# The first four experts' dots, gelu and v products between query halves 9 and 10, and the ring order that goes with it

## The edit

The query halves from 10 on, with their scores, their copies and exp(1), stand behind the first batch of four slots on TensorE and ScalarE; exp(0) stands after the copy of score 8. On VectorE `best(1)` stands behind the first batch. The product ALPHA * h that opens the two PSUM banks and its diagonal come earlier. The ring is reordered: slots 8 to 11 take the buffers of slots 0 to 3, slots 12 to 15 take the four buffers that held query weights, slots 16 to 19 take those of slots 4 to 7, and from slot 20 on each slot takes the buffer of the slot twelve before it.

```diff
--- before.py
+++ after.py
@@ -1629,6 +1629,7 @@
     end_of = {b.stop - 1: n for n, b in enumerate(batches)}
     HALF_SLOT = K // 2 - 1
     AHEAD, BEST = 4, 8
+    FIRST_BATCH_AT, EXP_AT = 10, 9
     with Phase(nc, "peer") as ph:
         W, KEYS = k["w_query"], k["keys"]
         WD, WO = k["w_delta"], (k["w_out"], k["w_out_late"][:])
@@ -1656,13 +1657,17 @@
         pair_cf, pair_eq = ph.sb("pair_cf", [P, AHEAD]), ph.sb("pair_eq", [P, AHEAD, BEST])
         eighths_i, eighths = ph.sb("eighths_int", [P, BEST], I32), ph.sb("eighths", [P, BEST])
         HID, GEL, ACTV = ph.sb("hid", [P, SLOTS]), ph.sb("gelu", [P, SLOTS]), ph.sb("act", [P, SLOTS])
-        own_rows = [(WO[1][:, 2 * r:2 * r + 2].rearrange("p b c -> p (b c)"), 0) for r in range(2)]
-        own_rows += [(gates[:], 0), (norm1.rearrange("p i c -> p (i c)"), 0)]
-
-        shared = [(k["rows"][r], 0 if i < 4 else 2 * (i - 4) + 10) for i, r in enumerate((6, 7, 2, 3, 0, 1, 4, 5))]
-        ROWS = [r for r, _ in own_rows + shared]
-        after_query = [q for _, q in own_rows + shared]
-        RING = len(ROWS)
+        own_rows = [WO[1][:, 2 * r:2 * r + 2].rearrange("p b c -> p (b c)") for r in range(2)]
+        own_rows += [gates[:], norm1.rearrange("p i c -> p (i c)")]
+
+        ROWS = own_rows + [k["rows"][r] for r in (6, 7, 2, 3, 0, 1, 4, 5)]
+        FREE, RING = 8, len(ROWS)
+        order = list(range(4)) + list(range(FREE, RING)) + list(range(4, FREE))
+        rows_of = [s if s < FREE else order[(s - FREE) % RING] for s in range(SLOTS)]
+        row = lambda s: ROWS[rows_of[s]]
+        fill_of = [rows_of[:s].count(r) + 1 for s, r in enumerate(rows_of)]
+        before = [max((t for t in range(s) if rows_of[t] == r), default=None) for s, r in enumerate(rows_of)]
+        after_query = {s: 2 * (r - FREE) + 10 for s, r in enumerate(rows_of) if fill_of[s] == 1 and r >= FREE}
         DIAG = [ph.sb(f"diag{r}", [P, P]) for r in range(DIAGS)]
         gain, bias, OUT = MB, mT[:].rearrange("p h t -> p (h t)"), MA
         norm2_row = W[0][0:1, :]
@@ -1711,18 +1716,18 @@
                     pool.wait_ge(sig["idx_soon"], s + 1)
                 elif s == AHEAD or s and s % K == 0:
                     pool.wait_ge(sig["idx"], s // K + 1)
-                if s >= RING:
-                    pool.wait_ge(sig["v_used"], s - RING + 1)
-                elif after_query[s]:
+                if before[s] is not None:
+                    pool.wait_ge(sig["v_used"], before[s] + 1)
+                elif s in after_query:
                     pool.wait_ge(sig["q_raw"], after_query[s])
-                nc.gpsimd.indirect_dma_start(ROWS[s % RING], None, io["peer_uv"],
-                                             bass.IndirectOffsetOnAxis(ap=(SOON if s < AHEAD else IDX)[:, s:s + 1], axis=0)).then_inc(rows_in[s % RING], 16)
+                nc.gpsimd.indirect_dma_start(row(s), None, io["peer_uv"],
+                                             bass.IndirectOffsetOnAxis(ap=(SOON if s < AHEAD else IDX)[:, s:s + 1], axis=0)).then_inc(rows_in[rows_of[s]], 16)
             pool.wait_ge(sig["idx_late"], 4)
             for i, s in enumerate(LATE_SLOTS):
-                pool.wait_ge(sig["v_used"], s - RING + 1)
-                nc.gpsimd.indirect_dma_start(ROWS[s % RING][:, 0:D], None, uv_of(D),
-                                             bass.IndirectOffsetOnAxis(ap=LATE[:, i:i + 1], axis=0)).then_inc(rows_in[s % RING], 16)
-            first, last = (ROWS[s % RING] for s in LATE_SLOTS)
+                pool.wait_ge(sig["v_used"], before[s] + 1)
+                nc.gpsimd.indirect_dma_start(row(s)[:, 0:D], None, uv_of(D),
+                                             bass.IndirectOffsetOnAxis(ap=LATE[:, i:i + 1], axis=0)).then_inc(rows_in[rows_of[s]], 16)
+            first, last = (row(s) for s in LATE_SLOTS)
             nc.gpsimd.indirect_dma_start(first[:, D:], None, uv_of(D), bass.IndirectOffsetOnAxis(ap=LATE[:, 2:3], axis=0)).then_inc(late_in[0], 16)
             for i in range(NH):
                 nc.gpsimd.indirect_dma_start(last[:, D + i * 512:D + (i + 1) * 512], None, uv_of(512),
@@ -1816,15 +1821,11 @@
                 pe.wait_ge(sig["h1"], i + 1)
                 turn(i, k["h1"]).then_inc(sig["h_turned"], 1)
             query(2)
-            for n in range(3, NQ):
+            for n in range(3, FIRST_BATCH_AT):
                 query(n)
                 scores(n - 1)
-            scores(NQ - 1)
-            pe.wait_ge(sig["alpha"], 1)
-            for c in range(NH):
-                nc.tensor.matmul(ACC[:, c, :], ALPHAS[:], half(k["h1"], c), start=True, stop=False)
             def weigh(s, c):
-                return nc.tensor.matmul(ACC[:, c, :], DIAG[s % DIAGS][:], ROWS[s % RING][:, D + c * 512:D + (c + 1) * 512], start=False, stop=s == SLOTS - 1)
+                return nc.tensor.matmul(ACC[:, c, :], DIAG[s % DIAGS][:], row(s)[:, D + c * 512:D + (c + 1) * 512], start=False, stop=s == SLOTS - 1)
 
             def widen(i):
                 if i == 0:
@@ -1833,14 +1834,23 @@
                     pe.wait_ge(sig["norm2"], i - 1)
                 mm(TP[:, i % 2, :], k["ones"][0:1, :], norm2_row[:, i * 512:(i + 1) * 512], start=True, stop=True).then_inc(sig["norm2_raw"], 1)
 
+            pe.wait_ge(sig["alpha"], 1)
+            pe.wait_ge(sig["hT"], NH)
+            for c in range(NH):
+                nc.tensor.matmul(ACC[:, c, :], ALPHAS[:], half(k["h1"], c), start=True, stop=False)
             for s in range(SLOTS - 1):
+                if s == SIZES[0]:
+                    for n in range(FIRST_BATCH_AT, NQ):
+                        query(n)
+                        scores(n - 1)
+                    scores(NQ - 1)
                 if s in range(WIDEN_AT, WIDEN_AT + 4 * NH, 2):
                     widen((s - WIDEN_AT) // 2)
                 pe.wait_ge(sig["diag"], s + 1)
                 if s in LATE_SLOTS:
                     pe.wait_ge(late_in[0], 16)
                 else:
-                    pe.wait_ge(rows_in[s % RING], 16 * (s // RING + 1))
+                    pe.wait_ge(rows_in[rows_of[s]], 16 * fill_of[s])
                 for c in range(NH):
                     last = weigh(s, c)
                 last.then_inc(sig["v_used"], 1)
@@ -1901,15 +1911,20 @@
             for i in range(NH):
                 act.wait_ge(sig["h_turned"], i + 1)
                 nc.scalar.copy(hT[:, 4 * i:4 * i + 4, :], TP[:, i].rearrange("p (b t) -> p b t", t=OWN)).then_inc(sig["hT"], 1)
+            nc.scalar.activation(ALPHAS[:], k["ident"][:], ACT.Copy, scale=ALPHA).then_inc(sig["alpha"], 1)
             take_query(2)
-            for n in range(3, NQ):
+            for n in range(3, FIRST_BATCH_AT):
                 take_query(n)
                 take_scores(n - 1)
-            take_scores(NQ - 1)
-            nc.scalar.activation(ALPHAS[:], k["ident"][:], ACT.Copy, scale=ALPHA).then_inc(sig["alpha"], 1)
-            exp(0)
-            exp(1)
+                if n == EXP_AT:
+                    exp(0)
             for b, mine in enumerate(batches):
+                if b == 1:
+                    for n in range(FIRST_BATCH_AT, NQ):
+                        take_query(n)
+                        take_scores(n - 1)
+                    take_scores(NQ - 1)
+                    exp(1)
                 if mine.start % K == K // 2 and mine.start // K + 2 < HEADS:
                     exp(mine.start // K + 2)
                 act.wait_ge(sig["dot"], mine.stop)
@@ -2006,8 +2021,8 @@
                         ts(LATE[:, 2 + i:3 + i], at, scale, base, ALU.mult, ALU.add).then_inc(sig["idx_late"], 1)
 
             def dot(s):
-                u = ROWS[s % RING][:, 0:D]
-                dve.wait_ge(rows_in[s % RING], 16 * (s // RING + 1))
+                u = row(s)[:, 0:D]
+                dve.wait_ge(rows_in[rows_of[s]], 16 * fill_of[s])
                 stt(out=u, in0=u, scalar=1.0, in1=k["h1"][:], op0=ALU.mult, op1=ALU.mult, accum_out=HID[:, s:s + 1]).then_inc(sig["dot"], 1)
 
             def activate(b):
@@ -2056,12 +2071,13 @@
             ch.step(scaled(1))
             shifted(1).then_inc(sig["h1"], 1)
             best(0)
-            best(1)
             dve.wait_ge(sig["h1"], NH)
             for s in range(SLOTS):
                 dot(s)
                 if s in end_of:
                     activate(end_of[s])
+                if s == SIZES[0] - 1:
+                    best(1)
                 if s % K == HALF_SLOT and s // K + 2 < HEADS:
                     best(s // K + 2)
             dve.wait_ge(sig["norm2"], 2 * NH)
```

## What the kernel has to compute

```python
q = einsum('td,dq->tq', xt, wq).reshape(n_tok, 8, 256)        # 8 heads, two halves of 128
s1 = einsum('thc,hnc->thn', q[..., :128], sub_k1)             # 128 keys per half
s2 = einsum('thc,hnc->thn', q[..., 128:], sub_k2)
v1, i1 = top_k(s1, 16); v2, i2 = top_k(s2, 16)
score, ci = top_k(all pairs v1 + v2, 16)                      # 16 experts per head and token
idx = ia * 128 + ib; gate = softmax(score)
hid = einsum('thkd,td->thk', u_tab[idx], x)                   # the "dots"
act = gelu(hid) * gate
out = einsum('thk,thkd->td', act, v_tab[idx])                 # the "v products"
h = layer_norm(ALPHA * h + out)
```

## Baseline

| what | before |
|---|---|
| time, median of 3 runs | 921.42 us (920.54 to 924.34) |
| profiled execution, time | 920.74 us |
| its span, slowest core (5) | 919.0 us (cores: 910.2 to 919.0) |
| PE busy | 769.8 us (84%) |
| DVE busy | 586.9 us (64%) |
| ACT busy | 280.7 us (31%) |
| gathers (software DMA queue) | 134.23 MB, 42.8% of the 16 DMA engines' span |
| DMA share and rate, 700 to 800 us | 0.99, 341 GB/s |
| one load of a ScalarE function table (exp or gelu) | 1.28 us |

### Profiler output for the unedited kernel

The page is one execution under the profiler, slowest core; times in us unless marked ns, Lnnn a source line. Parts: engine busy times, 40 slices in busy tenths (PEclk is TensorE's granted clock), DMA queues, the critical chain, the costliest instruction groups (busy, mean ns, idle before and its releaser), DMA issues. The chain is left out here.

```text
span 919.0 us, 13632 instructions; the slowest of 8 cores (910.2 to 919.0 us)
## 1 busy us (share of the span) xinstructions
PE 769.8 (84%) x5121; PEld 548.7 (60%) x5121; DVE 586.9 (64%) x1283; ACT 280.7 (31%) x583; POOL 316.1 (34%) x315
## 2 busy tenths in 40 slices
PE   5999999999979979999899988766686667676685
PEld 4889999999968768888645953222232222232231
DVE  7637787789866767877634847656646473834444
ACT  5543445522237723322201141212221121211012
POOL 6623243210000077787200325444232423244330
PEclk9999999999999999999999999999887988789889
DMA  8106323332398845543075989999999999999995
GB/s 250 35 11 133 68 59 77 77 54 92 53 301 241 246 77 148 171 142 126 25 240 173 340 277 330 341 338 342 336 336 338 343 340 331 349 332 347 331 349 175
DMA packets 69400, 199.18 MB, mean 217 GB/s; under 512 B 32805, under 2 KB 39477, under 8 KB 53080
## 3 DMA queue, kind: packets, MB, share of 16 engines
q0 software_dynamic: 18736, 134.23, 42.8%
q1 hardware_dynamic: 41768, 61.87, 24.0%
q10 hardware_dynamic: 8832, 2.23, 1.3%
HBM read 192.75 MB, written 5.55 MB: 216 GB/s over the span
## 5 line engine op out<-in xcount | busy, mean ns | idle before, releaser
L1827 PE MATMUL peer_mx<-kT,peer_diag 128*128 128x512 f32 x168 | 88.8, 680 | 39.7 <-ACT peer_diag L1923 38.0
L1827 PE MATMUL peer_mx<-vT,peer_diag 128*128 128x512 f32 x168 | 88.4, 675 | 32.5 <-ACT peer_diag L1923 32.5
L1827 PEld LDWEIGHTS peer_mx<-kT,peer_diag 128*128 128x128 f32 x168 | 35.4, 216 | 91.5 <-ACT peer_diag L1923 46.5
L1827 PEld LDWEIGHTS peer_mx<-vT,peer_diag 128*128 128x128 f32 x168 | 35.3, 216 | 84.0 <-ACT peer_diag L1923 42.0
L2011 DVE SCALAR_TENSOR_TENSOR vT<-vT,h_own 128x1024 f32<-128x1024 f32 x42 | 51.1, 1225 | 50.7 <-DMA vT<-in_peer_uv,peer_idx 50.6
L1916 ACT ACTIVATE peer_gelu<-peer_hid 128x4 f32<-128x4 f32 (+2 forms) x36 | 7.4, 205 | 249.0 <-DVE vT L2011 88.3
L2011 DVE SCALAR_TENSOR_TENSOR kT<-kT,h_own 128x1024 f32<-128x1024 f32 x42 | 51.0, 1224 | 47.7 <-DMA kT<-in_peer_uv,peer_idx 46.4
L1827 PE MATMUL peer_mx<-w_out_late,peer_diag 128*128 128x512 f32 x88 | 51.7, 741 | 32.9 <-ACT peer_diag L1923 32.9
L1718 POOL DMA_INDIRECT vT<-in_peer_uv,peer_idx x42 | 49.4, 1176 | 82.9 <-PE peer_mx L1827 65.3
L655 PE MATMUL kv_m<-hT_hi,wh 128*128 128x272 f32 (+1 forms) x336 | 74.6, 326 | 0.0
L655 PE MATMUL kv_m<-hT_hi,wl 128*128 128x272 f32 (+1 forms) x336 | 73.0, 322 | 0.0
(11 more groups left out here) (451 smaller groups left out, 1605.7 us busy)
## 6 DMA issues: line engine op xcount, KB each, us to landing
own_wg<-in_w_gates SPq DMA_DIRECT2D x24, 512.0 KB, 9.3
w_kv<-in_w_kv SPq DMA_DIRECT2D x15, 512.0 KB, 4.8
kT<-in_x SPq DMA_DIRECT2D x8, 512.0 KB, 9.1
vT<-in_w_branches SPq DMA_DIRECT2D x8, 512.0 KB, 4.9
w_query<-in_w_query SPq DMA_DIRECT2D x4, 1024.0 KB, 9.7
w_own<-in_w_own SPq DMA_DIRECT2D x7, 512.0 KB, 6.6
a_skewed<-room ACTq DMA_DIRECT2D x8, 272.0 KB, 4.0
delta_blocks<-a_skewed SPq DMA_DIRECT2D x34, 64.0 KB, 2.4
```

The source lines that it names most:

```text
L1827: return nc.tensor.matmul(ACC[:, c, :], DIAG[s % DIAGS][:], ROWS[s % RING][:, D + c * 512:D + (c + 1) * 512], start=False, stop=s == SLOTS ...
```

## Measured

Run time stayed within half a per cent, up by 0.32%.

| | before | after |
|---|---|---|
| time, median of 20 executions each, taken together | 925.03 us | 927.19 us |
| ratio after to before, 95% interval | | 1.0032 (1.0016 to 1.0047) |
| profiled execution, time | 920.74 us | 920.48 us |
| span of its slowest core | 919.0 us (core 5) | 918.8 us (core 3) |
| gather 17 issued after gather 1, median of 8 cores | 45.8 us | 51.5 us |

The change makes the kernel slower by 0.32%, about 3 us (1.5 to 4.3). Only executions in which no die ran at a lower clock enter the ratio, while the medians in the table are over all 20. Both medians of this comparison lie above the three executions shown ahead of the prediction: the kernel before has 925.03 us here against 921.42 us there, so 3.6 of the 5.8 us between 921.42 and 927.19 us are none of the change's doing.

A forecast was written before the change was run, and what follows sets the result against it. The prediction took the expert gathers to bound the end: the old hole moves, a second debt arises, and the sum is -1.4 to +1.9 us, close to nothing. It forecast 920.8 us, range 917.3 to 924.5.

The forecast's parts named there:

- The gathers bound the stretch: From about 508 us on, 128 expert gathers of about 3.07 us each set the end; only DMA standstill can be won.
- The hole of 3.9 us between 542 and 546 us: Before the change, DMA engines lose about 3.9 us with edges because the thirteenth gather waits for the first v product.
- gather 21 starts to move at 571.0 us: Comparison point without the change: the queue reaches this gather at 546.4 + 8 x 3.07 = 571.0 us.
- the sum of -1.4 to +1.9 us: Net effect claimed at the start of gather 21, after against before: -1.4 to +1.9 us, hence close to nothing.
- The hole moves to the first refill: With eight gathers issued, the queue dries near 530.1 us and data move near 533.5; a hole of 1.7 to 3.5 us.
- VectorE waits for the second gelu: VectorE waits until about 551 to 552.6 us, then starts the 9.5 us third top-16 search, done by 554 before.
- The forecast of 920.8 us: Predicted kernel time, range 917.3 to 924.5 us; within 0.5% had chance 0.85.
- The other side: VectorE's wait opens second and third holes, TensorE at lower clock after idling: 924.5 us; slower by over 0.5% had 0.09.

## Afterwards

### Why the prediction of no change was wrong

Gathers are counted from 1, one for each slot, and a hole is the time in which the DMA engines are short of work around the issue of a gather, as the median of eight cores.

The main cause, outright: the four slots of the second batch, and on VectorE the third top-16 search behind them, now wait until query halves 10 to 15, exp(1) and two table loads are through. Gathers 17 and 21 are therefore issued 5.7 and 6.0 us later after the first gather than before, the gather stream runs dry twice (holes of 2.35 and 2.6 us against 0.55 and 0.3 before), and the kernel takes 0.32% (0.16 to 0.47%), about 3 us, more. With exp(1) moved behind the second batch the ratio to the kernel before was 0.9999 (0.9984 to 1.0013); with four more table loads in front of the second gelu it was 1.0106 (1.0086 to 1.0125).

Point by point:

- *The gathers bound the stretch, and only holes in their stream count.* Right. Four more table loads, 6.0 us on the chain to gather 17, cost 6.8 us with about 2.3 of uncertainty. The sizes agree only roughly: two kernels with 4.7 and 4.8 us of idle DMA time in this stretch (with exp(1) put beside exp(2) and the third search moved ahead of the second gelu product, and with the search moved alone) had ratios of 0.9994 and 1.0024.
- *The hole of 3.9 us between 542 and 546 us is what the kernel before loses, so that without the change gather 21 starts to move at 571.0 us.* This step failed, and it is the term of the sum that was mis-sized. It was read from one core, the slowest. The hole at gather 13 is 4.0 us there, but over the eight cores its median is 1.25 us: 2.9 to 4.0 us on cores 3, 5 and 6, 0.6 to 1.3 us on the other five. On core 5 TensorE's first eight matmuls took 5.35 us after 2.31 us of idleness; on core 7, after the same 2.31 us, they took 3.70. That core 5 had the longest span, by 0.3 us over two others, didn't make its hole typical: core 3, with a hole of 2.9 us, had the shortest span of all, 910.2 us. With a hole 2.7 us shorter, the kernel before starts moving gather 21 2.7 us earlier than the 571.0 us that the sum compared with, and the sum of -1.4 to +1.9 us becomes +1.3 to +4.6 us. That range holds the measured 3 us. The issue times say the same: gather 13 came 40.7 us after gather 1 on core 5 and 38.45 us in the median. This is an estimate from one profiled execution; no run was made to test this term alone.
- *The hole moves to the first refill and is 1.7 to 3.5 us long.* It moved, but was smaller: 0.9 us at gather 9. The refill came sooner than thought, 2.26 us after the first product on core 7 and not 3.9 us, as the matmuls took 3.70 and not 5.35 us. The holes at gathers 9 and 13 together are 1.55 us after and 1.6 us before, medians added, so the early products win nothing there; eight gathers instead of twelve are queued when they start.
- *VectorE waits for the second gelu until 551 to 552.6 us, the third search follows, and gather 21 begins to move between 569.6 and 572.9 us.* Right to within about 1 us. On core 7 the gelu was done at 550.4 us and this gather was issued at 569.73, and some 2 us pass until data move.
- *The forecast of 920.8 us.* It lies 0.6 us below the 921.42 us of the kernel before, while the middle of the sum is 0.25 us above; nothing in the sum gives the difference.
- *The other side: this VectorE wait opens more holes, with TensorE at its lower clock after idle stretches, 924.5 us.* This is what happened. 921.42 x 1.0032 is 924.4 us. The mechanism was named, but set aside: with a comparison point 2.7 us too late, the wait seemed to cost next to nothing. That the measured 0.32% still lies within the 0.5% that got a chance of 0.85 is no merit of the sum: it had nearly nothing, and the other side lies within 0.5% too.
- *A hole at gather 17.* I left it out of the sum. It is 2.35 us, and the slower matmuls in front of it are enough to explain it: they took 6.39 instead of 3.70 us, 2.7 us more, after 4.28 us of idleness, with a granted clock of 0.50, the 1.2 GHz level. With TensorE kept busy by four extra products the hole was 0.65 us, but gather 21 was as late as before them and its hole grew from 2.6 to 3.05 us. The Trainium skill (TensorE: Matmul & The Clock Gate, "What's actually happening") has the array at 1.2 GHz after idleness and at 2.4 GHz when busy; this trace agrees, with 0.50 against 1.00 and 6.39 against 3.70 us.

On the loads, the Trainium skill (ScalarE: Activation LUTs, "Table sets: the hidden batching unit") advises batching activations by table set. Here that took back the whole loss: exp(0) and exp(1) shared one load before the change, were parted by it, and exp(1) put beside exp(2) gave a ratio of 0.9999. It isn't the only way: with exp(1) and its loads left in place, four extra products on TensorE and the third search moved ahead of the second gelu product gave 0.9987 (0.9968 to 1.0007).

Not tried: the new order of instructions with the old order of the buffers, so nothing here says what the reordering of the ring does on its own.

### What to carry to other kernels

Work that is pulled ahead of a block pushes the next of its kind behind that block, so follow the second and third batch through every in-order engine, not only the first. Where a hole in a transfer stream is the prize, measure it on all cores before it enters the sum. And when two chains end shortly after one another, look at both after curing one: with TensorE kept busy, the hole at gather 17 closed (2.35 to 0.65 us) and the one at gather 21 grew (2.6 to 3.05 us).

### What the runs showed of the hardware that I had not expected

In the run with four more table loads, a switch of ScalarE's table took 1.28 us plus 0.01 to 0.02 us until the activation, and the next load began as the activation ended: 1.50 us for each load with its activation, 6.0 us for four. The Trainium skill (ScalarE: Activation LUTs, "What ACT_TABLE_LOAD costs") gives 1.28 us for the load, which agrees, and 1.38 us of drain beside it, which no gap in these rows shows.

The same idle time was not always followed by the same clock. In the kernel before, TensorE stood idle for 2.31 us ahead of the first v products on all eight cores; the next eight matmuls took 5.35 and 5.39 us on cores 5 and 6 and 3.70 on the six others. After the change it stood idle for 4.28 us ahead of the second batch, and they took 6.04 to 6.75 us on all eight.

In the run with four extra products on TensorE and the third search moved ahead of the second gelu product, cores 4 and 5 were granted neither 0.50 nor 1.00 but 0.81 from 516 to 600 us. There the same eight matmuls took 4.49 us, and gather 17 came 54.7 and 54.6 us after gather 1 instead of the median of 49.9. Core 4, in busy times by stretch and in the timeline:

```profile
558.00:560.00 2.00, 1.92 (x4) 1.00 (x5) 2.00 (x5) 1.98 (x5) 0.00 (x0) 0.81 0.96 360
560.00:562.00 2.00, 2.00 (x5) 0.80 (x4) 2.00 (x3) 1.89 (x4) 0.75 (x1) 0.81 0.15 61
```

```profile
553.55 4.38 PE L1848 MATMUL peer_t<-h_own,peer_alpha 128*128 128x512 f32 x8
558.08 4.49 PE L1828 MATMUL peer_mx<-vT,peer_diag 128*128 128x512 f32 x8 [0.15 <-ACT peer_diag L1940]
```

The hole at gather 17 was 4.8 us on core 4 and 3.9 on core 5, against 0.3 to 1.1 us on the six other cores, although the order of the program was the same. What set those two cores to 0.81 isn't settled here.
